# Second feed-forward product with the activations stationary and 512 weight columns moving, and a token-major end of the block

## The edit

The second feed-forward product holds 128 hidden features by 128 tokens stationary and moves 512 columns of weights, so its result has tokens on the partitions. The weight strips of that product are laid out anew (`blocks`). `x1` is turned to token-major by sixteen transposes during the first eight strips of the feed-forward part; ScalarE copies it out of PSUM and sums its squares along the row. The residual, the last norm and its gain, which is now loaded as a row and broadcast, work on 512 or 1,024 features of a row at once. The products with ones, the spread of the last factor and GpSimd's sums of squares are gone.

```diff
         x1 = G[:, 0:KC * T]
-        x2g = G[:, KC * T:2 * KC * T]
-        sq = [ff_rows[:, j * T:(j + 1) * T] for j in range(2)]
-        total, r2 = ff_rows[:, 2 * T:3 * T], ff_rows[:, 3 * T:4 * T]
+        x2 = G[:, KC * T:2 * KC * T].rearrange("p (t c) -> p t c", t=NT)
+        x1_tok = G[:, 2 * KC * T:3 * KC * T].rearrange("p (t c) -> p t c", t=NT)
+        gain_row = mem_x[:, 0:D]
         probs = [mem_x[:, j * 1024:(j + 1) * 1024] for j in range(2)]
         relu = [q_raw[:, j * T:(j + 1) * T] for j in range(2)]
         hid = [q_raw[:, (2 + j) * T:(3 + j) * T] for j in range(2)]
-        ff_row = [q_rot[:, j * T:(j + 1) * T] for j in range(2)]
-        y_rows = mem_rows
...
-        def acc(m):
-            return bank(4 + m % 4, T, T * (m // 4))
+        def acc(half, t):
+            return bank(4 + 2 * half + t)
...
-            for s in range(9, STRIPS):
+            for s in range(9, FF0 + 4):
+                load(s)
+            sp.wait_ge(sig["turned"], NCH + NT)
+            sp.dma_start(gain_row, gfin[0:1, :].partition_broadcast(P).squeeze(1)).then_inc(gain_loaded, 16)
+            for s in range(FF0 + 4, STRIPS):
                 load(s)
             for j in range(4):
-                part = slice(2 * j * T, 2 * (j + 1) * T)
+                half, t = j % 2, j // 2
                 sp.wait_ge(sig["y_ready"], j + 1)
-                sp.dma_start(yT[:, part], x2g[:, part]).then_inc(y_stored[j], 16)
...
+                    if i == 3:
+                        turn_x1()
+
+            def turn_x1():
+
+                for half in range(2):
+                    for t in range(NT):
+                        for j in range(4):
+                            at = (4 * half + j) * T + t * P
+                            last = turn(acc(half, t)[:, j * P:(j + 1) * P], x1[:, at:at + P])
+                        last.then_inc(sig["x1_turned"], 1)
 
             def ff2(q):
                 hi, lo = hidden(q)
+                if q == 0:
+                    pe.wait_ge(sig["x1_copied"], 4)
                 for m in range(KC):
-                    s = ff2_strip(q, m)
-                    if q == QUARTERS - 1 and m >= 4:
-                        pe.wait_ge(sig["ff_scaled"], m - 3)
+                    s, half, pair = ff2_strip(q, m), m // 4, m % 4
+                    wh, wl = W_hi[s % W_SLOTS], W_lo[s % W_SLOTS]
                     pe.wait_ge(sig["w_lo"], s - HALVED + 1)
-                    for k in range(KC):
-                        if m == 0:
-                            pe.wait_ge(sig["hid_ready"], q * KC + k + 1)
-                        t = slice(k * T, (k + 1) * T)
-
-                        last = product(s, k, acc(m), hi[:, t], lo[:, t], q == 0 and k == 0 and m < 4,
-                                       q == QUARTERS - 1 and k == KC - 1, shared=True)
+                    for t in range(NT):
+                        for i in range(2):
+                            k = 2 * pair + i
+                            if half == 0 and t == 0:
+                                pe.wait_ge(sig["hid_ready"], q * KC + k + 1)
+                            tokens, cols = slice(k * T + t * P, k * T + (t + 1) * P), slice(512 * i, 512 * (i + 1))
+                            begin, end = q == 0 and k == 0, q == QUARTERS - 1 and k == KC - 1
+                            pe.matmul(acc(half, t), hi[:, tokens], wh[:, cols], start=begin, stop=False)
+                            pe.matmul(acc(half, t), hi[:, tokens], wl[:, cols], start=False, stop=False)
+                            last = pe.matmul(acc(half, t), lo[:, tokens], wh[:, cols], start=False, stop=end)
+                        if t == 0 and q == QUARTERS - 1 and pair == 3:
+                            last.then_inc(sig["first_done"], 1)
                     last.then_inc(sig["strip_done"], 1)
 
-            ff1(0)
-            pe.wait_ge(sig["x1_sum"], OUT)
-            pe.matmul(bank(3, T), ones, total, start=True, stop=True).then_inc(sig["x1_stat"], 1)
-            ff2(0)
-            for q in range(1, QUARTERS):
+            for q in range(QUARTERS):
                 ff1(q)
                 ff2(q)
-            pe.wait_ge(sig["x1_ms"], 1)
-            pe.wait_ge(sig["x2_sum"], KC - 1)
-            for j in range(NT):
-                pe.matmul(bank(2 + j, 1), total[:, j * P:(j + 1) * P], ones[:, 0:1], start=True, stop=False)
-            pe.wait_ge(sig["x2_sq"], KC)
-            for j in range(NT):
-                last = pe.matmul(bank(2 + j, 1), sq[(KC - 1) % 2][:, j * P:(j + 1) * P], ones[:, 0:1], start=False, stop=True)
-            last.then_inc(sig["x2_stat"], 1)
-            pe.wait_ge(sig["y_rows_ready"], 1)
-            spread(y_rows, bank(0), (0, P), sig["y_spread"])
...
+            def square_x2(half):
+
+                for t in range(NT):
+                    i, c = 2 * half + t, ST_Y_SUM + 2 * t + half
+                    act.wait_ge(sig["x2_ready"], i + 1)
+                    if half == 0:
+                        act.wait_ge(sig["x1_sum"], NT)
+                    else:
+                        act.wait_ge(sig["x2_sum"], i - 1)
+                    act.activation(ff_rows[:, 512 * t:512 * (t + 1)], x2[:, t, 512 * half:512 * (half + 1)], ACT.Square,
+                                   accum_out=st[:, c:c + 1]).then_inc(sig["x2_sum"], 1)
...
-                if m >= 2:
-                    act.wait_ge(sig["x1_sum"], m - 1)
-                act.activation(sq[m % 2], x1[:, t], ACT.Square).then_inc(sig["x1_sq"], 1)
...
+                    if i in (4, 5):
+                        for t in range(NT):
+                            half = i - 4
+                            act.wait_ge(sig["x1_turned"], 2 * half + t + 1)
+                            act.activation(x1_tok[:, t, 512 * half:512 * (half + 1)], acc(half, t), ACT.Copy)\
+                                .then_inc(sig["x1_copied"], 1)
+                    if i in (6, 7):
+                        t = i - 6
+                        act.wait_ge(sig["x1_copied"], 4)
+                        if t == 1:
+                            act.wait_ge(sig["x1_sum"], 1)
+                        act.activation(ff_rows[:], x1_tok[:, t, :], ACT.Square,
+                                       accum_out=st[:, ST_X1_SUM + t:ST_X1_SUM + t + 1]).then_inc(sig["x1_sum"], 1)
 
             for q in range(QUARTERS):
                 ff1(q)
-                if q == 0:
-                    act.wait_ge(sig["x1_stat"], 1)
-                    act.activation(r2, bank(3, T), ACT.Copy, scale=1.0 / D, bias=EPS).then_inc(sig["x1_ms"], 1)
                 for m in range(KC):
                     split_hi(ff2_strip(q, m) + W_SLOTS)
-                    if q == QUARTERS - 1:
-                        t = slice(m * T, (m + 1) * T)
-                        act.wait_ge(sig["x2_ready"], m + 1)
-                        if m >= 2:
-                            act.wait_ge(sig["x2_sum"], m - 1)
-                        act.activation(sq[m % 2], x1[:, t], ACT.Square).then_inc(sig["x2_sq"], 1)
-                        act.activation(x2g[:, t], x1[:, t], ACT.Copy, scale=col(C_GFIN + m)).then_inc(sig["x2g_ready"], 1)
-            act.wait_ge(sig["x2_stat"], 1)
-            mean_square(PS[:].rearrange("p (b c) -> p b c", c=512)[:, 2:2 + NT, 0], ST_Y_MS, NT, sig["x2_ms"])
+                    if q == QUARTERS - 1 and m == 5:
+                        square_x2(0)
+            square_x2(1)
...
+            def x2_of(half):
+
+                for t in range(NT):
+                    cols = slice(512 * half, 512 * (half + 1))
+                    if t == 0:
+                        dve.wait_ge(sig["first_done"], half + 1)
+                    else:
+                        dve.wait_ge(sig["strip_done"], ff2_strip(QUARTERS - 1, 4 * half + 3) + 1)
+                    dve.scalar_tensor_tensor(x2[:, t, cols], acc(half, t), st[:, ST_R2 + t:ST_R2 + t + 1], x1_tok[:, t, cols],
+                                             ALU.mult, ALU.add).then_inc(sig["x2_ready"], 1)
+
             for q in range(QUARTERS):
                 ff1(q)
                 if q == 0:
+                    dve.wait_ge(sig["x1_sum"], NT)
+                    dve.tensor_scalar(st[:, ST_R2:ST_R2 + NT], st[:, ST_X1_SUM:ST_X1_SUM + NT], 1.0 / D, EPS, ALU.mult, ALU.add)\
+                        .then_inc(sig["x1_ms"], 1)
                     dve.wait_ge(sig["x1_ms"], 1)
-                    dve.reciprocal(r2, r2).then_inc(sig["r2_ready"], 1)
+                    dve.reciprocal(st[:, ST_R2:ST_R2 + NT], st[:, ST_R2:ST_R2 + NT]).then_inc(sig["r2_ready"], 1)
                 for m in range(KC):
                     split_lo(ff2_strip(q, m) + LO_AHEAD)
-                    if q == QUARTERS - 1:
-                        t = slice(m * T, (m + 1) * T)
+                    if q == QUARTERS - 1 and m == 4:
                         dve.wait_ge(sig["r2_ready"], 1)
-                        dve.wait_ge(sig["strip_done"], ff2_strip(q, m) + 1)
```

(69 more changed lines are left out.)

## The computation

```python
def rms_norm(x, g):
    xf = x.astype(jnp.float32)
    y = xf * lax.rsqrt(jnp.mean(xf * xf, axis=-1, keepdims=True) + EPS)
    return (y * g.astype(jnp.float32)).astype(x.dtype)
...
        x = x + merged @ w_out[l]
        hf = rms_norm(x, ffn_norm_g[l])
        x = x + jnp.square(jax.nn.relu(hf @ w_ff1[l])) @ w_ff2[l]
    return rms_norm(x, final_norm_g)
```

## Where the time went without the edit

| | before |
|---|---|
| time, median of 3 | 417.46 us (417.43 to 417.99) |
| the profiled execution's own time | 417.04 us |
| its span (core 1, the slowest) | 415.2 us |
| spans of the 8 cores | 410.0 to 415.2 us |
| TensorE busy | 380.4 us, 92% of the span |
| TensorE's share of the chain that ended last | 74% |
| VectorE, ScalarE, GpSimd busy | 260.1, 218.1, 57.4 us |
| split of a strip: VectorE L744, ScalarE L516 (128x1024) | 1,259 and 1,056 ns each |
| product with ones (L491, two passes) | 0.60 us |
| granted TensorE clock from 260 to 400 us | 1.00 |

### Profiler output for the unedited kernel

One profiled execution on the slowest core, in us unless ns is written; L12 is line 12 of the kernel. 1 busy time (PEld: TensorE's weight loads), 2 busy tenths in 40 slices (PEclk: granted clock), 3 DMA queues, 4 the chain that ended last, 5 costly groups with the idle time before them and its releaser, 6 DMA issues.

```text
span 415.2 us, 7419 instructions; the slowest of 8 cores (410.0 to 415.2 us)
## 1 busy us (share of the span) xinstructions
PE 380.4 (92%) x3055; PEld 371.8 (90%) x3055; DVE 260.1 (63%) x355; ACT 218.1 (53%) x369; POOL 57.4 (14%) x57
## 2 busy tenths in 40 slices
PE   7848970999999999999899999999999999999991
PEld 5848970999998999999899999999999999999991
DVE  3435449677678675589975884366635664376843
ACT  4455991248665655534565653365434643456530
POOL 0000378040010000075321000000000000000330
PEclk9996996799999999999999999999999999999997
DMA  7989621444443544544564566545753567545402
GB/s 192 341 220 336 204 93 51 153 154 152 153 151 103 154 153 152 180 148 159 172 215 145 204 199 215 196 128 179 251 167 141 183 191 234 154 153 161 144 2 101
DMA packets 20193, 70.40 MB, mean 170 GB/s; under 512 B 2240, under 2 KB 2624, under 8 KB 20160
## 3 DMA queue, kind: packets, MB, share of 16 engines
q1 hardware_dynamic: 20160, 69.94, 52.4%
HBM read 68.88 MB, written 1.05 MB: 168 GB/s over the span
## 4 chain that ended last, share of the span: by engine, by line
PE 74%; DVE 4%; POOL 2%; issue 1%; ACT 1%; POOLq 0%; DVEq 0%
PE PS L242 23%; PE PS L244 22%; PE PS L243 22%; DVE M_lo L756 1%; POOL z_raw L1096 1%; PE PS L287 1%; POOL z_raw L1094 1%; DVE M_lo L981 1%; DVE z_raw L975 1%; PE PS L281 1%; PE PS L338 1%; PE PS L283 1%; PE PS L282 1%; PE PS L353 1%; PE PS L390 1%
## 5 line engine op out<-in xcount | busy, mean ns | idle before, releaser
L744 DVE TENSOR_TENSOR W_lo<-RAW,W_hi 128x1024 fp32r<-128x1024 f32 x118 | 148.3, 1259 | 44.7 <-ACT W_hi L516 42.5
L516 ACT ACTIVATE W_hi<-RAW 128x1024 fp32r<-128x1024 f32 x118 | 124.6, 1056 | 95.6 <-PE PS L244 75.6
L242 PE MATMUL PS<-H_hi,W_hi 128*128 128x256 f32 (+1 forms) x528 | 154.6, 293 | 10.4 <-ACT q_raw L543 7.5
L243 PE MATMUL PS<-H_lo,W_hi 128*128 128x256 f32 (+1 forms) x528 | 152.3, 288 | 0.0
L244 PE MATMUL PS<-H_hi,W_lo 128*128 128x256 f32 (+1 forms) x528 | 152.2, 288 | 0.0
L242 PEld LDWEIGHTS PS<-H_hi,W_hi 128*128 128x128 f32 x528 | 103.6, 196 | 15.2 <-ACT q_raw L543 7.9
L243 PEld LDWEIGHTS PS<-H_lo,W_hi 128*128 128x128 f32 x528 | 103.6, 196 | 0.0
L244 PEld LDWEIGHTS PS<-H_hi,W_lo 128*128 128x128 f32 x528 | 103.6, 196 | 0.0
L242 PE MATMUL PS<-M_hi,W_hi 128*128 128x256 f32 x208 | 59.3, 285 | 1.5 <-DVE M_lo L981 1.2
L243 PE MATMUL PS<-M_lo,W_hi 128*128 128x256 f32 x208 | 58.8, 283 | 0.0
L244 PE MATMUL PS<-M_hi,W_lo 128*128 128x256 f32 x208 | 58.8, 283 | 0.0
(11 more groups left out here) (155 smaller groups left out, 358.4 us busy)
## 6 DMA issues: line engine op xcount, KB each, us to landing
RAW<-weights SPq DMA_DIRECT2D x118, 512.0 KB, 3.5
G<-rows SPq DMA_DIRECT2D x5, 512.0 KB, 13.0
RAW<-weights SPq DMA_DIRECT2D x4, 256.0 KB, 8.5
mem_x<-memT SPq DMA_DIRECT2D x2, 512.0 KB, 13.3
yT<-G SPq DMA_DIRECT2D x4, 256.0 KB, 2.6
XC<-xT SPq DMA_DIRECT2D x2, 320.0 KB, 8.8
C<-small SPq DMA_DIRECT2D x1, 640.0 KB, 15.0
XC<-xT SPq DMA_DIRECT2D x1, 480.0 KB, 5.7
```

What stands on the lines that cost most here:

```text
L242: pe.matmul(out, wh, hi, start=start, stop=False, skip_group_check=shared)
L243: pe.matmul(out, wh, lo, start=False, stop=False, skip_group_check=shared)
L516: act.activation(W_hi[s % W_SLOTS][:], RAW[s % RAW_SLOTS][:], ACT.Copy).then_inc(sig["w_hi"], 1)
L744: dve.tensor_tensor(W_lo[s % W_SLOTS][:], RAW[s % RAW_SLOTS][:], f32(W_hi[s % W_SLOTS][:]), ALU.subtract)\
```

## On the chip

Run time went down by 0.97%.

| | before | after |
|---|---|---|
| time, median of 4 runs each | 417.65 us (417.43 to 417.99) | 413.92 us (413.22 to 414.21) |
| ratio, 95% interval | | 0.9903 (0.9884 to 0.9922) |
| the profiled execution's own time | 417.04 us | 414.21 us |
| its span, slowest core | 415.2 us (core 1) | 412.4 us (core 4) |
| TensorE busy, products | 380.4 us, 3,055 | 376.8 us, 2,675 |

The kernel is faster by 3.7 us, 0.97% (0.78 to 1.16). The forecast was 414.4 us in 412.6 to 416.4.

A forecast was written before the change was run, and what follows sets the result against it. TensorE, never waiting in the feed-forward part, was taken as the bound: 417.46 - 5.1 (fewer instructions) + 1.75 (transposes) - 0.44 (product with ones) + 0.7 (tail) = 414.4 us, range 412.6 to 416.4.

The forecast's parts named there:

- The gain forecast: Second feed-forward product: halving 768 instructions to 384 at unchanged columns removes 384 times 13.3 ns, 5.1 us, all on the path.
- The bound: Feed-forward part: TensorE never waits and bounds the stretch that changes, so the 5.1 us removed is all on the path.
- The transposes: Sixteen transposes of x1 added to TensorE's path: about 1.75 us, from eight that took 1.03 us including 0.16 us drain.
- The product with ones that went: Product with ones on TensorE's path: 0.60 us, about 0.44 us without drain, is removed.
- The tail: After the last product: 4.6 us instead of 4.0 to the first final scaling, scalings near 2.6 us; 0.7 us more.
- The wait for the first scaling: From the end of the last product to the first final scaling: grows from 4.0 us to 4.6 us.
- The other side: Second feed-forward product: fixed 13.3 ns grows with width, 512-wide step 0.240 us, time about 419.5 us; slower had chance 0.06.

## Looking back

### Why the prediction was right

**The main cause.** Each product costs TensorE 13.3 ns beside its columns in this program, and the change halves the products of the second feed-forward product from 768 to 384 with the columns unchanged. The forecast drew a line through the steps of two widths in the trace before, 0.120 us at 256 columns and 0.147 us at 320, and read 0.227 us at 512 from it; the trace after shows 0.227 us. The gain forecast was 384 x 13.3 ns = 5.1 us. With the products cut back to 256 columns and everything else of the change kept, the kernel took 418.2 us, 0.29% (0.12 to 0.45) more than before the change, and the stretch from the first product of the output projection to the last product of the feed-forward part, in which TensorE never pauses, grew by 5.05 us against the change. So the fewer, wider products are the cause, and the token-major form alone would have lost.

The Trainium skill, "TensorE: Matmul & The Clock Gate", section "Back-to-back issue gap", gives a fixed 2.5 ns beside the columns for a single product at the full clock and about 131 ns for each of a sustained row of products of 512 columns. This program's products do neither: 0.120 us at 256 and 0.227 us at 512 columns at a granted clock of 1.00 leave 13.3 ns beside the columns. The measurement decides. Whether those 13.3 ns belong to the product or to the load of its stationary block is open: every product here has its own load, and no run separated the two.

**The bound.** The forecast said that TensorE never waits in the feed-forward part and that saved issue time therefore shows fully. It did: from the first product of the output projection to the last product of the feed-forward part TensorE is busy in all of 203.25 us before and in all of 199.53 us after. The 3.72 us between them match the gain of the time, 3.73 us, closer than the latter is known (0.8 us either way).

**The transposes.** The forecast put sixteen at 1.75 us on the path, by eight of the same kind elsewhere. They cost 1.75 us, and making them twice added another 1.74 us to the stretch. The product with ones that went was put at 0.44 us. The trace before bears that out: its two passes start 0.24 us ahead of the next product, whose successor comes after 0.31 us instead of 0.12, 0.43 us in all.

```profile
243.58 0.60 PE L491 MATMUL PS<-ff_rows,C 128*128 128x256 f32 x2
243.82 0.47 PE L242 MATMUL PS<-M_hi,W_hi 128*128 128x256 f32 x1
244.13 0.28 PE L243 MATMUL PS<-M_lo,W_hi 128*128 128x256 f32 x1
```

The sum of the three, -5.1 + 1.75 - 0.44 = -3.8 us, is the measured -3.72 within 0.1.

**The tail: the term that was mis-sized.** The forecast added 0.7 us after the last product: 0.6 until the first of the four final scalings, and scalings that stay near 2.6 us, 0.1 more than before. The wait for the first scaling grew by 0.13 us only, from 4.02 to 4.15, because every piece came a little under the bound taken for it: the two gain multiplications took 2.35 us and not 2.52, VectorE's work on the last block of 512 columns 0.70 and not 0.8, the small sums and GpSimd's power with its handovers 1.1 and not 1.25. The scalings take 1.68 us and not 2.6: the new form multiplies by a per-partition scalar with all data in SBUF, where the old one read a second tensor from PSUM. It is the second tensor that costs and not its place: with the factor as a second tensor in SBUF the four took 2.50 us, as from PSUM (2.48). The Trainium skill, "VectorE: DVE Perf Modes", section "The perf-mode tier table", says that such a float32 operation with a scalar reaches twice the rate and one with two tensors does not; the traces agree in direction, 0.42 us for each of four in a row of 128x512 with the scalar and 0.62 us with a broadcast second tensor. But the faster scalings did not shorten the end: from the last product to the end of the span the time stayed equal, 9.98 against 9.92 us on the slowest cores, because what is left after the last scaling grew from 3.26 to 3.99 us. What sets the end from the first store on is the 1 MB of output: from the first store to the end of the span passed 5.03 us before and 5.16 after. With the scalings slowed to 2.50 us in the changed kernel it was 5.18 us; the last scaling was done 0.8 us later and the end came only 0.26 us later in the median of the cores, about the delay of the first store. This rests on one traced execution of each kernel. So the term was 0.1 us and not 0.7. The forecast of 414.4 us is 0.5 us above the measured 413.92, which is inside the interval of the time; it would be 0.2 us further off had it started from the final median before, 417.65 us, and not from 417.46.

**The other side.** The forecast named a fixed part that grows with the width, so that a 512-wide product takes 0.240 us and the time is 419.5 us. The step of 0.227 us rules it out. The kernel with its products cut back to 256 columns, which has the additions without that gain, shows about what that would have cost: 418.2 us.

### What to carry to other kernels

Where TensorE is never idle, measure the step from start to start at two widths: the slope is the columns, the rest is paid for every product, and here a form with fewer, wider products took that rest away. Whether fewer loads of the stationary block would do the same was not tried. Exchanging which operand moves is such a form when the other operand has more columns, but it turns the result around; count the transposes and the new end of the block against it, here 1.75 of 5.1 us. A saving in the last operations before the output stores counted here only as far as it let the first store go earlier; look whether the stores that follow keep the DMA engines busy to the end, as they did here, before you work on such operations.

### What the runs showed of the hardware

Products of operands that the program declares as float32r (32 bits), with a load of a 128x128 stationary block before each, took 0.120, 0.147 and 0.227 us from start to start at 256, 320 and 512 columns and a granted clock of 1.00: one column per 0.417 ns and 13.3 ns on top. At 256 columns the step was the same with weights or with activations stationary. Sixteen or thirty-two transposes of 128x128 float32 in a row took 0.104 to 0.109 us each. VectorE multiplied four blocks of 128x512 float32 in a row by a per-partition scalar in 1.68 us and by a broadcast second tensor in 2.50 us, all in SBUF, and in 2.48 us by a second tensor in PSUM. Four stores of 256 KB that followed each other ended the span 5.03 to 5.18 us after the first was issued, at some 290 to 400 GB/s.
